# Two transformer layers on one core: waits block by block in the branch merge, another order of the last additions, roots by tile, and a later load of the next layer's first weight chunk

### What is the reference?

```python
z = (jax.nn.sigmoid(ga) * (o_na @ p["w_br_na"])
     + jax.nn.sigmoid(gs) * (o_swa @ p["w_br_swa"])
     + jax.nn.sigmoid(gr) * (o_ret @ p["w_br_ret"]))
x = x + g1 * (z @ p["w_out"])
h2 = _rms(x, p["norm2_g"]) * (1 + sc2) + sh2
x = x + g2 * _hier_moe(h2, p)          # end of the layer
...
y_prompt = _rms(xp, final_norm_g)      # after two layers
y_sample = _rms(xs, final_norm_g)
```

### What does the change do?

In the first block column of the branch merge, TensorE waits for each block of `o_lo` by itself and not for four at a time. At the end of a layer VectorE adds the gathered pair of tile 1 before the PSUM sum of tile 0, takes tile 1 before pair 2, and does the next layer's first two low quarters after all of the sums; the order is the same in both layers. The last roots are taken in three parts and not in two, so each tile's scaling waits for its own root. SyncE issues the load of the next layer's first z chunk only once the first of the six gathers is in; the second chunk waits for the last gather, as before.

```diff
@@ loads, SyncE
+                if item[0] == "z" and item[1] and item[2] == 0:
+                    sp.wait_ge(yg_loaded[0], item[1] * 16)
                 if item[0] == "z" and item[1] and item[2] == 1:
                     sp.wait_ge(yg_loaded[2 * TILES - 1], item[1] * 16)
@@ branch merge, TensorE
-                        if j == 0:
-                            pe.wait_ge(o_lo, l * KT + 4 * h + 4)
-                            if h == 1:
-                                pe.wait_ge(gate_ready, l * GT + GT)
+                        if j == 0 and h == 1:
+                            pe.wait_ge(gate_ready, l * GT + GT)
...
                         for kk in range(4):
                             k = 4 * h + kk
+                            if j == 0:
+                                pe.wait_ge(o_lo, l * KT + k + 1)
@@ end of a layer, VectorE
                 pair_summed(0)
-                if l + 1 == DEPTH:
-                    pair_summed(1)
+                pair_summed(1)
                 tile_summed(0)
+                tile_summed(1)
+                pair_summed(2)
+                tile_summed(2)
                 if l + 1 < DEPTH:
-                    pair_summed(1)
-                    tile_summed(1)
-                    dve.wait_ge(summed, l * TILES + TILES)
                     first_low_quarters(l + 1)
-                pair_summed(2)
-                if l + 1 == DEPTH:
-                    tile_summed(1)
-                tile_summed(2)
@@ last scaling, VectorE
-                dve.wait_ge(rstd_ready, DEPTH * RS + (2 if t == TILES - 1 else 1))
+                dve.wait_ge(rstd_ready, DEPTH * RS + t + 1)
@@ roots, GpSimd
-            def norm_roots(ready):
+            def norm_roots(ready, parts=((0, TILES - 1), (TILES - 1, TILES))):
 
-                for t0, t1 in ((0, TILES - 1), (TILES - 1, TILES)):
+                for t0, t1 in parts:
...
-            norm_roots(DEPTH * SSQ)
+            norm_roots(DEPTH * SSQ, [(t, t + 1) for t in range(TILES)])
```

### What does the profiler show before the change?

How to read it: one execution, slowest core, us unless ns; L and a number is a source line. 1 busy time by engine, 2 the same in 40 slices (tenths; PEclk the granted TensorE clock), 3 DMA queues, 4 the chain that set the end, 5 groups by cost and what they waited for, 6 DMA issues and landing times.

```text
span 1157.8 us, 23661 instructions
## 1 busy us (share of the span) xinstructions
PE 1078.5 (93%) x9845; PEld 895.0 (77%) x9845; DVE 689.8 (60%) x1477; ACT 440.6 (38%) x946; POOL 197.0 (17%) x224
## 2 busy tenths in 40 slices
PE   4999999999999989999879999999999998999995
PEld 2667778889897678888657677888998885888883
DVE  3535565645476657776663335655455858577667
ACT  4442245543423423332342232655234333333332
POOL 0021140000020123222211111300000301332313
PEclk9999999999999999999989999999999999999998
DMA  9988897223336699999846998421242467799985
GB/s 324 348 234 223 233 340 247 74 79 103 115 110 254 210 370 364 360 373 372 318 152 201 246 221 247 144 63 48 80 143 95 127 252 273 265 357 364 366 309 186
DMA packets 136335, 265.96 MB, mean 230 GB/s; under 512 B 9846, under 2 KB 91926, under 8 KB 128032
## 3 DMA queue, kind: packets, MB, share of 16 engines
q1 hardware_dynamic: 119280, 220.18, 55.6%
q0 software_dynamic: 16192, 42.06, 12.8%
q10 hardware_dynamic: 752, 2.15, 0.5%
HBM read 248.71 MB, written 26.74 MB: 238 GB/s over the span
## 4 chain that ended last, share of the span: by engine, by line
PE 78%; DVE 9%; DMA 6%; ACT 3%; issue 2%; POOL 1%; SPq 0%; DVEq 0%; POOLq 0%; ACTq 0%
PE ps L1036 17%; PE ps L827 16%; PE ps L1244 13%; PE ps L1285 6%; PE ps L1156 6%; PE ps L1171 5%; DMA arena<-in_ada_w 3%; PE ps L749 2%; DMA ring<-in_w_in 2%; PE ps L1234 2%; DMA arena<-scratch_xs,token_i 2%; PE ps L980 2%; PE ps L1020 2%; PE ps L1002 2%; PE ps L1323 1%
## 5 line engine op out<-in xcount | busy, mean ns | idle before, releaser
L627 DVE TENSOR_TENSOR w_lo<-ring,w_hi 128x512 fp32r<-128x512 f32 x128 | 87.7, 690 | 132.2 <-ACT w_hi L617 132.0
L617 ACT ACTIVATE w_hi<-ring 128x512 fp32r<-128x512 f32 x128 | 80.3, 631 | 209.8 <-PE ps L827 145.6
L624 DVE TENSOR_TENSOR w_lo<-ring,w_hi 128x512 fp32r<-128x512 f32 x128 | 88.1, 689 | 109.3 <-ACT w_hi L615 109.3
L1036 PE MATMUL ps<-h_hi,w_hi 128*128 128x384 f32 x384 | 133.8, 348 | 4.7 <-ACT arena L2452 4.7
L615 ACT ACTIVATE w_hi<-ring 128x512 fp32r<-128x512 f32 x128 | 80.3, 629 | 148.7 <-PE ps L1036 103.3
L1036 PE MATMUL ps<-h_hi,w_lo 128*128 128x384 f32 x384 | 128.7, 335 | 0.0
L1036 PE MATMUL ps<-h_lo,w_hi 128*128 128x384 f32 x384 | 128.7, 335 | 0.0
L827 PE MATMUL ps<-w_hi,h_hi 128*128 128x512 f32 x288 | 116.1, 403 | 5.0 <-issue 2.6
L827 PE MATMUL ps<-w_hi,h_lo 128*128 128x512 f32 x288 | 113.1, 393 | 0.0
L827 PE MATMUL ps<-w_lo,h_hi 128*128 128x512 f32 x288 | 113.0, 392 | 0.0
L1244 PEld LDWEIGHTS ps<-arena,ring 128*64 128x64 f32 x1920 | 80.2, 137 | 7.8 <-issue 7.8
(11 more groups left out here) (347 smaller groups left out, 2189.7 us busy)
## 6 DMA issues: line engine op xcount, KB each, us to landing
ring<-in_w_in SPq DMA_DIRECT2D x48, 1024.0 KB, 5.4
ring<-in_ada_w SPq DMA_DIRECT2D x34, 1024.0 KB, 9.8
ring<-in_w_down SPq DMA_DIRECT2D x18, 1024.0 KB, 12.6
ring<-in_w_up SPq DMA_DIRECT2D x16, 1024.0 KB, 11.2
ring<-in_w_gate SPq DMA_DIRECT2D x14, 1024.0 KB, 12.0
arena<-in_w_gate SPq DMA_DIRECT2D x10, 1024.0 KB
arena<-in_ada_w SPq DMA_DIRECT2D x8, 1024.0 KB, 10.9
ring<-in_w_out SPq DMA_DIRECT2D x8, 1024.0 KB, 5.1
```

The lines of the kernel that those rows point to most:

```text
L617: eng.activation(w_hi[:, q % 2], ring[:, slot, 2 * q:2 * q + 2, :], ACT.Copy).then_inc(whi_ready, 1)
L624: eng.tensor_tensor(gate_weights(w_lo, q), ring[:, SLOT[seg, l, c], k0:k0 + 4, j * P:(j + 1) * P], gate_weights(w_hi, q).bitcast(F32), ALU ...
L627: eng.tensor_tensor(w_lo[:, q % 2], ring[:, SLOT[seg, l, c], 2 * q:2 * q + 2, :], w_hi[:, q % 2].bitcast(F32), ALU.subtract).then_inc(wlo_ ...
L1036: mm = pe.matmul(ps[:, bank, 0:TOK], gate_weights(wx, q)[:, kk, :], hx[:, k, :], start=(k == 0 and n == 0), stop=(k == KT - 1 and n == 2))
```

### What were the times without the change?

| what | value |
|---|---|
| median of three runs | 1163.63 us (1163.27 to 1164.51) |
| profiled execution: its own time, its span | 1159.58 us, 1157.8 us |
| TensorE, matmul: busy | 1078.5 us (93%) |
| VectorE, ScalarE, GpSimd: busy | 689.8 us (60%), 440.6 us (38%), 197.0 us (17%) |
| the chain that ended last | TensorE 78%, VectorE 9%, DMA 6%, ScalarE 3% |
| lines of that chain | L1036 (gates) 17%, L827 (z) 16%, L1244 (experts) 13%, L1156 (branch merge) 6% |
| granted TensorE clock at 312 to 315, 315 to 318, 318 to 321 us | 0.74, 0.69, 1.00 |

### What was expected?

The prediction took the chain that ended last as the bound, with gains at three places on it: 4.5 + 1.2 + 0.7 = 6.4 us. It forecast 1157.3 us, with a range of 1154.6 to 1161.0 us.

### Faster or slower?

Over 15 runs of each kernel the time went from a median of 1162.42 us (1158.09 to 1169.67) to 1156.06 us (1149.99 to 1161.29). The profiled execution of the changed kernel has a span of 1153.3 us (1157.8 before).

What follows compares the result with a forecast made beforehand.

Steps and rivals of the forecast that it cites:

- TensorE can start 1.5 us earlier without overtaking VectorE: Branch merge: with a wait per block TensorE starts after the first low block, 1.5 us earlier, its matmuls not overtaking VectorE.
- With a shorter idle time the clock stays up, at 6 in 10, for up to 1.3 us more: Branch merge: idle time cut to about 1.2 us keeps TensorE's clock at its upper level, giving up to 1.3 us more.
- The merge is worth 4.5 us at a mean: Branch merge in both layers, earlier start and possible clock gain together: 3.0 to 5.6 us, 4.5 at a mean.
- the upper case: Branch merge of both layers: the top of the predicted 3.0 to 5.6 us, with the clock staying at its upper level.
- What the merge gains is not swallowed later: Stages behind the merge follow TensorE; the counter-case had expert-weight waits swallow the gain and a late chunk, ending near 1167 us.
- The modulation copy comes 1.2 us earlier once the pair addition stands in front of the sums: End of layer 0: pair 1's addition moves into idle time before the sums; last sum and modulation come about 1.2 us earlier.
- The end of the kernel gains 0.7 us: Kernel end: pair addition goes behind tile 1, the third tile waits for its own root; about 0.7 of 1.22 us is left.
- The later z chunk costs nothing: Layer seam: the held-back z chunk costs nothing if it lands by about 584 us; at least 6 us remain.
- the predicted sum of 6.4 us: Whole kernel: 4.5 us for the merges, 1.2 us for layer 0's end and 0.7 us for the kernel's end.

### Why was the prediction right, and where its terms were off?

The main cause is the branch merge: TensorE no longer waits for four low blocks but starts on the first. The kernel before with that edit alone took 1154.68 us where the kernel before took 1162.93 us (medians), a ratio of 0.9938 over all executions, and the whole change has the ratio 0.9938 as well. In the traces the edit takes 2.7 us out of each layer (12.06 to 9.31 us and 12.01 to 9.31 us from VectorE's first low block to TensorE's second 48 matmuls), 5.5 us in all.

Point by point:

- *TensorE can start 1.5 us earlier without overtaking VectorE.* Right in kind, 1.3 to 1.4 us in size: it starts 0.70 us after the first block's start and not 2.06 us after it, and then runs its 48 matmuls in 8.58 us, without a wait between blocks.
- *With a shorter idle time the clock stays up, at 6 in 10, for up to 1.3 us more.* It stayed up in both layers. Before, TensorE had been idle for 2.71 us, the granted clock then was 0.74 and 0.69, and the first matmuls started 0.32 us apart and the later ones 0.17 us apart, the lower level (1.2 GHz) and the upper one (2.4 GHz). With the idle time at 1.35 us the granted clock is 1.00 and from the second on they start 0.17 to 0.18 us apart. That the idle time is the cause, and not the writing of the blocks beside the matmuls, is shown by filling it: with two matmuls ahead of the old wait and an idle time of 0.95 us behind them, the first 48 took 8.60 us at an unchanged start, and the kernel took 1158.50 us, a ratio of 0.9960. Between these idle times the outcome is not settled: ahead of layer 1's first z chunk TensorE was idle for 2.59 to 2.60 us in all six kernels, and the chunk's 36 matmuls took 8.45 and 8.47 us in two of them and 9.82 to 10.04 us in the other four. The Trainium skill, "TensorE: Matmul & The Clock Gate", Part 1, calls the throttled state the default that activity releases; the trace agrees, 9.97 us against 8.60 us for the same work. The same part puts the distance from one matmul's start to the next at its columns divided by 1.2 GHz in that state, which for 384 columns is 0.32 us, an estimate that the 0.32 us of the trace bears out.
- *The merge is worth 4.5 us at a mean.* This term was put too low by 1.0 us: both layers got the upper case, 5.5 us in the traces, and 4.5 us was a mean over a clock that then held in both.
- *What the merge gains is not swallowed later.* Right. In the profiled executions the second 48 of layer 0's merge start 0.92 us earlier than before; the next layer's modulation weights, which TensorE waits for behind the experts, land 0.97 us earlier. With the idle time filled it was 2.36 and 2.56 us.
- *The modulation copy comes 1.2 us earlier once the pair addition stands in front of the sums.* Measured 1.38 us (7.24 to 5.86 us). What it is worth behind that is less clear. From the first tile's sum to layer 1's fifth z chunk, the three kernels with the old order of the additions took 70.3 to 70.8 us and the three with the new one 66.0 us (z chunk not held back), 66.1 us (all of the change but the block waits) and 68.9 us (the change): 1.4 us here, over 4 us in the two others. The changed kernel lost part of it again: TensorE ran its first z chunk in 8.47 us, where it took 10.04 us before, but the fourth chunk's weights took 11.25 us to land (10.18 us before, 11.29 us with the block waits alone), TensorE was idle for 2.38 us (1.30 us before), and the chunk then took 10.03 us and not 8.44 us. All of the change but the block waits took 1158.55 us, a ratio of 0.9974 whose interval (0.9945 to 1.0003) does not exclude that it gains nothing.
- *The end of the kernel gains 0.7 us.* This step failed: the traces show no gain there. The pair addition behind tile 1 and a root for each tile do bring the end of the last scaling 0.44 us nearer to the first tile's sum (9.70 to 9.26 us), although the third scaling waits 0.72 us for its root. But the span does not end with the scaling: in all six traces it ends 5.4 us after GpSimd's last root, and 3.4 to 4.1 us after the last scaling. From the first tile's sum to the end of that root it was 7.71 us and is 7.94 us. The prediction followed VectorE's scalings to the end and not GpSimd's last root, although it had the third tile wait for it; GpSimd's step ahead of the third root took 1.30 us where the same step ahead of the second root took 0.19 us (the last section); by these two figures, as an estimate, 1.11 us less in that step would have made the end 0.9 us earlier than before. What fills the 5.4 us is not shown.
- *The later z chunk costs nothing.* It was held back until 572.49 us and did not delay VectorE's low quarters, which come behind the sums. It buys nothing that could be shown either: the changed kernel without it took 1155.52 us, ratio 0.9952 with an interval of 0.9926 to 0.9979 that overlaps that of the whole change, and the first tile's sum still waited for TensorE and not for a gather.

The terms as the traces show them, 5.5 us for the merges, 1.4 us for the seam and nothing for the end, are 6.9 us, inside the interval of the ratio (5.5 to 9.0 us). The times alone do not show what the seam adds, since the block waits alone have the same ratio as the whole change. That the predicted sum of 6.4 us came so near is in part luck: the merge was put 1.0 us too low and the end 0.7 us too high. The span of the profiled execution fell by 4.5 us only: of this pair of executions, the later one had lost 1.84 us by layer 0's merge, in stages that the change does not touch (the last gates' transposes start at 310.31 us before and at 312.15 us after; 1.35 us of it are 16 attention matmuls that took 2.93 us and not 1.58 us), and 0.49 us between layer 1's merge and its first tile's sum.

### What carries over to other kernels?

Where TensorE waits for the last of several blocks that another engine makes one by one, and its own pace is about theirs, wait for each block: the start moves up by nearly the time of all blocks but one, and a shorter idle time can keep the clock as well, which here was worth as much again (1.3 us for the start and 1.4 us for the clock, of 2.7 us in a layer). Ask of such a gap not only how long it is but also how slowly the work behind it runs; if it can't be shortened, a few matmuls into a free bank can bring back the second part, as two did here. Check at the end of a kernel which engine's last instruction the end of the span follows: here it was GpSimd's, and the 0.44 us saved on VectorE's scalings bought nothing in these traces. Measure changes this small by distances inside one trace, since whole executions of one kernel differ by more than the change is worth.

### What did the runs show of the hardware that was not expected?

In the last stage the small GpSimd steps on 128 values took longer or shorter with what VectorE ran beside them. GpSimd in the timeline of the changed kernel's end:

```profile
1142.49 1.03 POOL L2636 TENSOR_SCALAR msq<-ssq 128x1 f32<-128x1 f32 x1 [7.54 <-ACT work L2292]
...
1144.26 0.19 POOL L2636 TENSOR_SCALAR msq<-ssq 128x1 f32<-128x1 f32 x1
...
1146.00 1.30 POOL L2636 TENSOR_SCALAR msq<-ssq 128x1 f32<-128x1 f32 x1 [0.91 <-ACT work L2292]
1147.38 0.55 POOL L2637 TENSOR_TENSOR rstd<-msq,mhalf 128x1 f32<-128x1 f32 x1
```

The same step takes 0.19 us beside the sum that reads PSUM (from 1143.51 us), but 1.03 us beside the pair addition, with both inputs in SBUF, and 1.30 us beside the scaling, also out of SBUF; both long ones end within 0.05 us of VectorE's instruction (1143.52 against 1143.48 us, 1147.30 against 1147.25 us). The kernel without the held-back chunk and the one without the block waits repeat the 1.03, 0.19 and 1.30 us. The root itself (`rstd`) took 1.43 us in the kernel before, where it started 0.26 us into a scaling, and 0.55 us in the changed kernel where it started 0.23 us ahead of one (1144.54 us). The Trainium skill, "SBUF — State Buffer", under "SBUF: two separate sides", has VectorE and GpSimd share a port pair that one instruction holds to its end, also a VectorE instruction with two SBUF inputs against a GpSimd one that reads SBUF; these rows agree, though no run changed an operand to test it. So roots by tile, beside additions and scalings out of SBUF, are not as short as the step alone.

The releaser that the view names for TensorE's start in the merge before was a ScalarE gate; the start moved with the low blocks, and with the block waits the view names VectorE. A wait behind several semaphores is better read by what moves it.
